# Half of the second layer's memory keys moved into the first routing, with the first layer's expert units put into slots in another order

**Profiler page.** The page is one execution under the profiler, slowest core; times in us unless marked ns, Lnnn a source line. Parts: engine busy times, 40 slices in busy tenths (PEclk is TensorE's granted clock), DMA queues, the critical chain, the costliest instruction groups (busy, mean ns, idle before and its releaser), DMA issues.

```text
span 1462.8 us, 24638 instructions
## 1 busy us (share of the span) xinstructions
PE 1401.9 (96%) x10704; PEld 1018.3 (70%) x10704; DVE 802.5 (55%) x1186; ACT 566.1 (39%) x842; POOL 52.3 (4%) x43
## 2 busy tenths in 40 slices
PE   6999999999899999999999998999999999999998
PEld 6887444443696545444598787788889979778886
DVE  4766111221756221221678878577667887758764
ACT  4542111101442111111465576653445566764342
POOL 0010000000120000000000000010000000001000
PEclk9999999999899999999999999999999999999999
DMA  9448999999368999999253344320455334433032
GB/s 380 163 145 347 422 422 422 423 421 423 119 231 353 375 422 422 422 423 421 109 170 127 129 146 144 116 89 4 140 193 201 124 128 145 144 115 117 4 116 86
DMA packets 47490, 340.26 MB, mean 233 GB/s; under 512 B 5296, under 2 KB 5296, under 8 KB 7568
## 3 DMA queue, kind: packets, MB, share of 16 engines
q1 hardware_dynamic: 45504, 328.03, 57.8%
q0 software_dynamic: 1872, 10.57, 1.9%
HBM read 337.53 MB, written 1.05 MB: 231 GB/s over the span
## 4 chain that ended last, share of the span: by engine, by line
PE 84%; DVE 8%; ACT 5%; issue 1%; DMA 1%; SPq 0%; DVEq 0%
PE bank L542 50%; PE bank L905 15%; PE bank L946 8%; PE bank L849 4%; PE bank L548 3%; DVE d_lo L1857 2%; PE bank L878 1%; ACT d_hi L1442 1%; PE bank L883 1%; ACT arena L1628 1%; ACT arena L1403 1%; DMA ring<-wsecond 1%; PE bank L888 1%; DMA ring<-wfirst 0%; PE bank L931 0%
## 5 line engine op out<-in xcount | busy, mean ns | idle before, releaser
L1857 DVE TENSOR_TENSOR d_lo<-ring,d_hi 128x2048 fp32r<-128x2048 f32 (+2 forms) x111 | 249.4, 2255 | 107.6 <-ACT d_hi L1442 107.3
L1442 ACT ACTIVATE d_hi<-ring 128x2048 fp32r<-128x2048 f32 (+2 forms) x115 | 216.0, 1886 | 143.5 <-PE bank L542 113.7
L542 PE MATMUL bank<-arena 64*64 64x64 f32 (+7 forms) x3680 | 178.5, 235 | 14.9 <-issue 4.6
L542 PE MATMUL bank<-xT_hi,d_hi 128*128 128x256 f32 x592 | 169.6, 286 | 8.8 <-DVE d_lo L1857 8.8
L542 PEld LDWEIGHTS bank<-arena 64*64 64x64 f32 (+4 forms) x3680 | 149.5, 139 | 40.1 <-issue 15.5
L1403 ACT ACTIVATE arena<-bank 128x512 f32<-128x512 f32 (+4 forms) x188 | 101.8, 551 | 179.3 <-PE bank L542 135.5
L542 PE MATMUL bank<-xT_hi,d_lo 128*128 128x256 f32 x592 | 168.1, 284 | 0.0
L542 PE MATMUL bank<-xT_lo,d_hi 128*128 128x256 f32 x592 | 167.5, 283 | 0.0
L542 PE MATMUL bank<-d_hi,xT_hi 128*128 128x512 f32 (+1 forms) x400 | 158.4, 396 | 2.3 <-DVE d_lo L1857 2.0
L542 PE MATMUL bank<-d_hi,xT_lo 128*128 128x512 f32 (+1 forms) x400 | 156.7, 392 | 0.0
L542 PE MATMUL bank<-d_lo,xT_hi 128*128 128x512 f32 (+1 forms) x400 | 155.8, 390 | 0.0
(11 more groups left out here) (357 smaller groups left out, 2035.0 us busy)
## 6 DMA issues: line engine op xcount, KB each, us to landing
ring<-wmoe SPq DMA_DIRECT2D x84, 1024.0 KB, 16.5
ring<-wsecond SPq DMA_DIRECT2D x80, 1024.0 KB, 4.8
arena<-wmoe SPq DMA_DIRECT2D x72, 1024.0 KB, 16.8
ring<-wfirst SPq DMA_DIRECT2D x30, 1024.0 KB, 4.9
wide<-wmoe SPq DMA_DIRECT2D x24, 1024.0 KB, 19.4
xT_raw<-wmoe SPq DMA_DIRECT2D x12, 1024.0 KB, 19.4
rows<-lnrows POOLq DMA_DIRECT2D x4, 1024.0 KB, 7.5
ring<-wsecond SPq DMA_DIRECT2D x4, 848.0 KB, 10.5
```

Source lines behind the costliest of these rows:

```text
L542: mark(nc.tensor.matmul(o, lhsT, rhs, start=start, stop=stop, skip_group_check=loose), full)
L1442: nc.scalar.activation(high_of(u)[:, 0:width], raw[u % NRAW][:, 0:width], ACT.Copy).then_inc(sem("piece_high"), 1)
L1857: v.tensor_tensor(d_lo[u % NRAW][:, 0:width], raw[u % NRAW][:, 0:width], high_of(u)[:, 0:width], SUB).then_inc(sem("piece_low"), 1)
```

**Timings so far.**

| what | value |
|---|---|
| time, median of 3 | 1464.4 us (1463.57 to 1464.43) |
| the profiled execution: time, span | 1464.97 us, 1462.8 us |
| busy: TensorE, VectorE, ScalarE | 1401.9, 802.5, 566.1 us |
| split of a 1 MB piece: ScalarE (L1442), VectorE (L1857), mean | 1.886, 2.255 us |
| issue to landing, median: `ring<-wfirst`, `ring<-wmoe`, 1 MB each | 4.9, 16.5 us |
| DMA over the span | 340.26 MB, mean 233 GB/s |

**Reference program.**

```python
for i in range(DEPTH):                       # DEPTH = 2
    z = x @ w_in[i]                          # u, v, q (layer 0); gates, conv input, q (layer 1)
    tok = spatial_gating(...)                # layer 0; a short convolution in layer 1
    xa = memory_cross_attention(q, mem, w_kv[i])   # k, v = split(mem @ w_kv[i])
    o = concatenate([tok, xa]) @ w_out[i]
    x = layer_norm(ALPHA * x + o, ln1_g[i], ln1_b[i])
    f = grouped_moe(x, router_w, router_b, w_gate[i], w_up[i], w_down[i])  # 16 experts, 2 per token
    x = layer_norm(ALPHA * x + f, ln2_g[i], ln2_b[i])
```

**Modification.**

`kvk1` is cut into `kvk1a` and `kvk1b`. `kvk1a` stays in its place; `kvk1b` is loaded as the last piece of the layer and multiplied in two parts of 24 matmuls: one after the transposes of the normed tokens, the other between the router and the choice of experts, each in place of fillers. In SyncE's program the last two pieces (`kvv1`, second, and `kvk1b`) are issued after the first five expert units, and no longer ahead of them; the further units of layer 0 take their slots in a new order (`FILLED`). VectorE and ScalarE split `kvk1b` behind `kvv1`, VectorE ahead of the residual.

```diff
-          ("kvk1", 2, PROJ, True), ("wo0a", 2, PROJ, True), ("wo0b", 2, PROJ, True), ("kvv1", 2, PROJ, True)],
+          ("kvk1a", 1, PROJ, True), ("wo0a", 2, PROJ, True), ("wo0b", 2, PROJ, True), ("kvv1", 2, PROJ, True), ("kvk1b", 1, PROJ, True)],
...
-        SLOT_OF = list(range(NSLOT + NEARLY)) + [(u - NEARLY) % NSLOT for u in range(NSLOT + NEARLY, UNITS)]
+        FILLED = ((0, 1, 2, 3, 4, 6, 7, 10, 8, 11, 12, 13, 14, 9, 5), tuple(range(NSLOT)))
+        SLOT_OF = [list(order) + [NSLOT] + [order[(u - NEARLY) % NSLOT] for u in range(NSLOT + NEARLY, UNITS)] for order in FILLED]
...
-                for u in range(FIRST_PIECES[i] - (2 if i else 0)):
+                for u in range(FIRST_PIECES[i] - 2):
                     at = load((wfirst0, wfirst1)[i], at)
...
                 for u in range(UNITS):
-                    slot = SLOT_OF[u]
+                    slot = SLOT_OF[i][u]
+                    if i == 0 and u == len(EARLY):
+                        for _ in range(2):
+                            at = load(wfirst0, at)
...
                         sp.wait_ge(sem("router_done"), i + 1)
+                        if i == 0 and slot == NSLOT:
+                            sp.wait_ge(sem("piece_free"), PIECE_AT["kvk1b"] + 1)
...
+            def late_keys(m):
+
+                if m == 0:
+                    late_piece[:] = [v3(half, KD) for half in piece("kvk1b", 0)]
+                    pe_eng.wait_ge(bank_free[6], pe.reuse(6))
+                hi, lo = late_piece
+                cols = slice(m * P, (m + 1) * P)
+                for k in range(KD):
+                    three_T(banks[6][:, m * T:(m + 1) * T], (hi[:, k, cols], lo[:, k, cols]), (memT_hi[:, k, :], memT_lo[:, k, :]),
+                            k == 0, k == KD - 1, full=6 if m and k == KD - 1 else None)
+                if m:
+                    pe.close()
...
-                    proj_T("kvk1", memT, (5, 6))
+                    proj_T("kvk1a", memT, (5,), tiles=2)
...
-                    transpose_tokens(x_nat, "x_first", "x_ready", 0, 0, 2)
+                    transpose_tokens(x_nat, "x_first", "x_ready", 0, 0, 0, late=lambda: late_keys(0))
...
-                busy(4, 3)
+                if i == 0:
+                    late_keys(1)
+                else:
+                    busy(4, 3)
...
-                    two_tiles(kT, 6, 1)
...
-                    high_to("kvv1")
+                    high_to("kvk1b", 1)
...
+                if i == 0:
+                    two_tiles(kT, 6, 1)
...
                 if i == 0:
-                    low_to("kvv1")
+                    low_to("kvk1b", 1)
                     dve_eng.wait_ge(sem("x_loaded"), 16)
```

More of the change, by code:

```diff
@@ L292, in two_blocks @@
         SPILL_SLOTS = EARLY + (NORMED,) + TOKENS
-        SLOT_OF = list(range(NSLOT + NEARLY)) + [(u - NEARLY) % NSLOT for u in range(NSLOT + NEARLY, UNITS)]
-        LOADS = [SLOT_OF.count(slot) for slot in range(NSLOT + NEARLY)]
-        LOAD_NO = [SLOT_OF[:u].count(SLOT_OF[u]) + 1 for u in range(UNITS)]
-        LAST_USE = [max(u for u in range(UNITS) if SLOT_OF[u] == slot) for slot in range(NSLOT + NEARLY)]
+        FILLED = ((0, 1, 2, 3, 4, 6, 7, 10, 8, 11, 12, 13, 14, 9, 5), tuple(range(NSLOT)))
+        SLOT_OF = [list(order) + [NSLOT] + [order[(u - NEARLY) % NSLOT] for u in range(NSLOT + NEARLY, UNITS)] for order in FILLED]
+        LOADS = [of.count(slot) for of in SLOT_OF[0:1] for slot in range(NSLOT + NEARLY)]
+        LOAD_NO = [[of[:u].count(of[u]) + 1 for u in range(UNITS)] for of in SLOT_OF]
+        LAST_USE = [[max(u for u in range(UNITS) if of[u] == slot) for slot in range(NSLOT + NEARLY)] for of in SLOT_OF]
         c2 = Carve()
@@ L465, in load @@
                     if 0 <= n - sum(FIRST_PIECES[0:i + 1]) < NRAW:
-                        sp.wait_ge(sem("unit_free"), UNITS * i + LAST_USE[RAW_SLOT[n % NRAW]] + 1)
+                        sp.wait_ge(sem("unit_free"), UNITS * i + LAST_USE[i][RAW_SLOT[n % NRAW]] + 1)
                 sp.dma_start(raw[n % NRAW][:, 0:width], src[:, at:at + width]).then_inc(sem(f"piece_raw{n % NRAW}"), 16)
@@ L484, in _ @@
                 for u in range(UNITS):
-                    slot = SLOT_OF[u]
+                    slot = SLOT_OF[i][u]
+                    if i == 0 and u == len(EARLY):
+                        for _ in range(2):
+                            at = load(wfirst0, at)
                     if u >= NSLOT + NEARLY:
-                        sp.wait_ge(sem("unit_free"), UNITS * i + max(w for w in range(u) if SLOT_OF[w] == slot) + 1)
+                        sp.wait_ge(sem("unit_free"), UNITS * i + max(w for w in range(u) if SLOT_OF[i][w] == slot) + 1)
                     elif i and slot in (0, NSLOT):
@@ L582, in busy, with transpose_tokens @@
                     mm(banks[b][:, :], ident, cst[:, 0:4 * P])
-            def transpose_tokens(src, first, second, waiting=0, between=0, after=0, halves=None):
+            def late_keys(m):
[9 more added lines that the diff above has]
+                    pe.close()
+            late_piece = []
+            def transpose_tokens(src, first, second, waiting=0, between=0, after=0, halves=None, late=None):
                 if waiting:
@@ L605, in transpose_tokens @@
                     busy(4, after)
+                if late:
+                    late()
                 for g in range(4):
@@ L892, in unit @@
                     u += PAIR_UNITS * p
-                    slot = SLOT_OF[u]
-                    pe_eng.wait_ge(sem(f"unit_full{slot}"), 16 * (LOADS[slot] * i + LOAD_NO[u]))
+                    slot = SLOT_OF[i][u]
+                    pe_eng.wait_ge(sem(f"unit_full{slot}"), 16 * (LOADS[slot] * i + LOAD_NO[i][u]))
                     return v4(slots[slot], 2, 2)
@@ L1440, in high_to @@
                         if split == 1 and 0 <= h - HIGHS[sum(FIRST_PIECES[0:n + 1])] < NHIGH:
-                            act_eng.wait_ge(sem("unit_free"), UNITS * n + LAST_USE[HIGH_SLOT[h % NHIGH]] + 1)
+                            act_eng.wait_ge(sem("unit_free"), UNITS * n + LAST_USE[n][HIGH_SLOT[h % NHIGH]] + 1)
                     nc.scalar.activation(high_of(u)[:, 0:width], raw[u % NRAW][:, 0:width], ACT.Copy).then_inc(sem("piece_high"), 1)
@@ L1487, in _ @@
                     roots(2)
-                    high_to("kvk1", 1)
                     copy_out(vmem[:, 1, :], 6, banks[6][:, :])
-                    high_to("kvk1")
+                    high_to("kvk1a")
                     act_eng.wait_ge(sem("par_loaded"), 64)
@@ L1976, in _ @@
                     layer_norm(vv, vv, rowa_sb[:, R_SGUG:R_SGUG + MIX], rowa_sb[:, R_SGUB:R_SGUB + MIX], "sgu_v_ready", "sgu_v_ready")
-                    low_to("kvk1", 1)
                     copy_out(vmem[:, 0, :], 1, banks[1][:, :])
-                    low_to("kvk1")
+                    low_to("kvk1a")
                     dve_eng.wait_ge(sem("router_high"), 1)
@@ L2846 @@
     first = [cat([across(w_kv[0][:, 0:512]), across(w_in[0][:, 1024:1536]), across(w_in[0][:, 0:512]), tiles(w_in[0][:, 512:1024]),
-                  tiles(w_kv[0][:, 512:1024]), across(w_kv[1][:, 0:512])] + w_o[0] + [tiles(w_kv[1][:, 512:1024])]),
+                  tiles(w_kv[0][:, 512:1024]), tiles(w_kv[1][:, 0:256])] + w_o[0] + [tiles(w_kv[1][:, 512:1024]), tiles(w_kv[1][:, 256:512])]),
              cat([across(w_in[1][:, 1536:2048])] + [across(w_in[1][:, n:n + 512]) for n in (0, 512, 1024)] + [w_o[1][n][:, lo:lo + HALF_SLOT] for lo in (HALF_SLOT, 0) for n in range(2)])]
```

**Estimate beforehand.** TensorE was taken as the bound; 3.5 us saved, but late pieces and splits start the router 5.5 us later. Predicted 1469.3 us, range 1463.5 to 1474.0; the step from 5.5 us to that time is not itemised.

**Outcome.** New time over old: 1.0089, so slower.

The changed kernel takes 1476.89 us (median of 4; 1475.52 to 1478.04) against 1463.99 us before (median of 4; in the series of the experiments the kernel before took 1464.16 and 1464.43 us): 12.9 us slower, a ratio of 1.0089 (95% interval 1.0077 to 1.0102). The profiled execution took 1475.52 us, with a span of 1473.3 us; it is the fastest of the four.

A forecast was written before the change was run, and what follows sets the result against it.

The forecast's parts named there:

- The main cause: Before the residual: the last two pieces queue behind five expert units, VectorE's split comes first, so normed tokens come at 134.3 us.
- The saving: Block at 76.38 us: 48 of 104 matmuls removed, 5.8 us; 3.5 us kept, output projection starting near 91.5.
- The wait: Transposes ahead of the output projection need a bank ScalarE empties only after the token product, moving little more than 2.3 us.
- The landing: Weight queue opens at 97.1 us; eight 1.05 MB transfers take 19.9 us plus 2.4 us latency, the last landing near 119.4.
- From the norm to the router: After the norm: 0.9 us of transposes and 2.9 us of key matmuls; possible clock loss, a microsecond or two more.
- Forecast for the router: Router after the second layer's late keys: starts at 138.1 us instead of 132.56, 5.5 us later.
- The slots: Expert stage: TensorE busy 226.2 of 227.1 us, no unit waited for, so a better slot order wins nothing.

**Why the prediction was right in direction and wrong in size.**

The forecast was 1469.3 us, 4.9 above the kernel before, and 1474.0 at most; 1476.89 us were measured.

**The main cause.** The last two weight pieces of the layer (the second half of the values and the late half of the keys) are issued behind five 1 MB expert units, and VectorE splits both of them ahead of the residual. The last piece landed at about 123.9 us, the residual began at 128.02 us instead of 116.30, and the choice of experts came 11.6 us later, at 151.26 us, where the chain of the kernel before has

```profile
139.70 2.24 PE bank L542 x12
```

This was forecast, and experiments show it: that queue order alone, put into the kernel before with no key moved, cost 7.1 us (1471.26 us, against 1464.16 of the kernel before in that series); undone in the changed kernel together with the late piece's place ahead of the residual, it left 1.9 us of the 12.9 by the medians (1466.08 us; about 3 us by the ratio). Undoing the queue alone gave 1472.61 us, and moving the late split alone 1476.95 us, no gain: each hides the other. In the trace of the last, the residual came 2.2 us sooner after the start of the output projection, but that start was 2.6 us later, half of it in an attention whose loss of clock is not explained.

**The saving was the step that failed.** The forecast took out 5.8 us of matmuls and counted 3.5 us of it as kept, because the transposes behind them wait for VectorE's token product, which was to move by little more than the dropped split of 2.3 us; 0.16 us was kept. The wait was right, but the whole change has one more move, which the forecast passed over and the diff printed above does not show: ScalarE and VectorE now copy the values out of their banks before they split the keys' first half. ScalarE's rows, two of the kernel before and two of the kernel after, and GpSimd's after:

```profile
70.83 1.90 ACT L1442 ACTIVATE d_hi<-ring 128x2048 fp32r<-128x2048 f32 x1
75.28 0.60 ACT L1403 ACTIVATE arena<-bank 128x512 f32<-128x512 f32 x1 [2.55 <-PE bank L542]
...
75.14 0.60 ACT L1429 ACTIVATE arena<-bank 128x512 f32<-128x512 f32 x1 [4.36 <-PE bank L548]
75.63 3.70 ACT L1468 ACTIVATE d_hi<-ring 128x2048 fp32r<-128x2048 f32 x2
...
79.42 4.86 POOL L2756 TENSOR_TENSOR d_lo<-ring,d_hi 128x2048 fp32r<-128x2048 f32 x1 [65.12 <-ACT d_hi L1468]
```

ScalarE's bank was ready only at 75.14 us, so the split that had begun at 70.83 and the next one ran from 75.63 to 79.33 us, about where the second half's and its successor had been, and all behind them stayed: GpSimd's split from 79.42 us, VectorE's small split of the router held up for 4.57 us behind it, the token product at 86.89 us. In the kernel with the pieces ahead of the units and the late split behind the norm, putting the split first again on both engines started the output projection 3.5 us earlier, at 91.72 instead of 95.19 us, and the time fell from 1466.08 to 1462.69 us: the 3.5 us were there to have. That it was ScalarE's order that cost them is read from the trace and was not tried alone: VectorE had finished its copy at 73.98 us and then stood idle for 3.58 us until ScalarE's split was done. That the gain equals the forecast's figure is partly luck: the product did not simply follow a dropped split of 2.3 us. GpSimd's split ended 1.9 us earlier, and the product ended 1.1 us behind it instead of 2.6.

VectorE's 128x128 subtraction took 0.28 us when it ran ahead of GpSimd's and 4.57 us when it met it. The Trainium skill's page "SBUF — State Buffer" (Who interferes with whom) says that a VectorE instruction with two inputs in SBUF contends with a GpSimd instruction that reads SBUF, and that the order of issue decides who blocks. The trace agrees: GpSimd's split began at 79.42 us, the subtraction 0.4 us later, and both ended within 0.2 us of each other. So it does in the token product, which took 5.32 us instead of 1.23 when it met GpSimd's split.

**The landing: right, with a late start.** The forecast had the queue open at 97.1 us, 5.6 us into the output projection, and eight transfers (a value piece, five units, the two pieces) land by 119.4, 22.3 us later. By the same working the queue opens at 100.45 (94.85 and 5.6; the trace has the first of the eight issued at 100.73), because the saving was missing, and the last piece landed 23.4 us later, at 123.85: the landing itself was 1.1 us off. The Trainium skill's page "DMA: Bandwidth & Descriptors" (Two DMAs through the same engine are not ordered) says that within one queue of one DMA engine descriptors start in order. The trace agrees: the last piece, issued at 111.93 us behind the units, took 11.92 us to land, where the median of the pieces in the kernel before is 4.9 us.

**From the norm to the router: 1.6 us more.** Between the end of the norm and the late matmuls 2.5 us passed, where 0.9 was counted for the 16 transposes. TensorE had waited 6.0 us, and the clock that it was granted from 137.5 to 142 us was 0.54, close to the lower of its two levels (1.2 of 2.4 GHz); they took 3.68 us, and 1.75 us at full clock in the kernel with the pieces ahead of the units and the late split behind the norm. The forecast named this and left it out of its central sum.

**A microsecond that was not forecast.** From the choice of experts to the next layer's first projection 242.5 us passed, 241.2 before. In the five kernels with the keys in the routing (the changed one and four variants of it) this was 242.4 to 243.2 us; in the kernel before with the queue order alone it was 240.9. What it is stays open (below).

**The sum.** Forecast for the router: 5.5 us later (its time of 1469.3 us adds 4.9 to the kernel before; where the other 0.6 went it does not say). Added to that: 3.3 us (the saving not kept), 1.1 (the landing), 1.6 (the transposes) and 1.3 (the next layer's start): 12.8 us. That is how much later the next layer's first projection starts in the traces, first before, then after:

```profile
380.91 11.74 PE bank L542 x96
...
393.76 11.55 PE bank L548 x96
```

That it agrees so closely with the 12.9 us between the medians is luck: the two profiled executions are 10.5 us apart in their spans (1462.8 and 1473.3 us), so what follows was 2.3 us shorter in the one after, for a reason that stays open; executions of the changed kernel alone differ by 2.5 us.

**The slots.** That their order would win nothing is borne out: in the expert stage TensorE was busy for 225.9 of 226.8 us after the change, and before it for all but 0.9 us too. No run changed the order alone.

**What to carry to other kernels.**

A prefetch that runs ahead of the last small loads of a stage is paid for by whoever needs those loads: behind five units of 1 MB a piece took 11.9 us to land instead of 4.9, and a split queued ahead of the critical residual turned that into time. When matmuls are taken out of a block, look for what ends there next, and read every move of a copy or split in the diff: a copy put ahead of a split, on ScalarE and on VectorE, took back a saving of 3.5 us. Two faults in front of one wait hide each other, so undo them together as well as one by one.

**What the runs showed of the hardware that was not expected.**

At the start of the second layer TensorE makes two of the transposes and then stands still, with nothing that the profile names as the reason. The chain of the changed kernel:

```profile
384.75 0.66 PE bank L619 x2
385.41 2.43 issue
387.85 1.54 PE bank L619 x6
```

In the five kernels with keys in the routing the gap was 2.3 to 3.0 us; it was not there in the kernel before, nor in the one with the queue order alone. Ahead of it in TensorE's program stands a branch (`spilt > 0`) none of whose instructions appears in these traces, and the five kernels have another number of TensorE instructions ahead of it; whether either is the cause was not tried.
